# Inverse root of the RMS norms by logarithm and exponential in place of square root and reciprocal

### What does this kernel compute?

```python
def rmsnorm(x, gain, eps=RMS_EPS):            # RMS_EPS = 1e-6
    xf = x.astype(jnp.float32)
    y = xf * lax.rsqrt(jnp.mean(xf * xf, axis=-1, keepdims=True) + eps)
    return (y * gain.astype(jnp.float32)).astype(x.dtype)

for l in range(DEPTH):                        # DEPTH = 2
    hn = rmsnorm(h, norm_gain[l])
    proj = hn @ w_in[l]
    ...
    h = h + jnp.concatenate([do, fo], axis=-1) @ w_out[l]
out = rmsnorm(h, final_gain)                  # the x of the second block

h_ctx = modulate(rms_norm(ctx_s, g_mix_pre[layer]), csh_a, csc_a)
h_lat = modulate(rms_norm(x, g_mix_pre[layer]), sh_a, sc_a)
mix = token_mixer(h_lat, ...)
x = x + gt_a * rms_norm(mix, g_mix_post[layer])
h_ffn = modulate(rms_norm(x, g_ffn_pre[layer]), sh_f, sc_f)
ffn = conv_ffn(h_ffn, ...)
x = x + gt_f * rms_norm(ffn, g_ffn_post[layer])
```

### What does the change do?

The square root with its fused scale and epsilon on ScalarE and the reciprocal on VectorE go. In their place VectorE makes mean plus epsilon from the sum of squares (one instruction on 128x1 to 128x4 numbers), ScalarE takes the logarithm, and then, after a wait for it, the exponential of minus half of it. VectorE's instruction stands in its list where the reciprocal stood, and ScalarE waits for it. The epsilon column and its memset go.

```diff
 def statistics(tag, tiles, ready, cols, junk):          # ScalarE
...
                     e.activation(junk[0:r, :], x, ACT.Square, accum_out=cols[0:r, i:i + 1]).then_inc(*squared.mark((tag, i)))
-                e.wait_ge(*squared.at((tag, len(tiles) - 1)))
-                e.activation(cols[0:r, :], cols[0:r, :], ACT.Sqrt, scale=1.0 / D, bias=EPS[0:r, :]).then_inc(*root.mark(tag))
+                e.wait_ge(*mean_sq.at(tag))
+                e.activation(cols[0:r, :], cols[0:r, :], ACT.Ln).then_inc(*logged.mark(tag))
+                e.wait_ge(*logged.at(tag))
+                e.activation(cols[0:r, :], cols[0:r, :], ACT.Exp, scale=-0.5).then_inc(*rstd.mark(tag))
...
-            def inverse(tag, cols, r=128):               # VectorE
-
-                e.wait_ge(*root.at(tag))
-                e.reciprocal(cols[0:r, :], cols[0:r, :]).then_inc(*rstd.mark(tag))
+            def mean(tag, n, cols, r=128):
+
+                e.wait_ge(*squared.at((tag, n - 1)))
+                e.tensor_scalar(cols[0:r, :], cols[0:r, :], 1.0 / D, 1e-6, ALU.mult, ALU.add).then_inc(*mean_sq.mark(tag))
...
             def final_scale(p):
 
-                inverse(("fin", p), RSTD[:, 2 * p:2 * p + 2])
+                mean(("fin", p), 2, RSTD[:, 2 * p:2 * p + 2])
                 e.wait_ge(*rstd.at(("fin", p)))
...
                     r = RSTD[:, t0:t0 + 4]                # the two groups at the end, ScalarE
-                    e.wait_ge(*end_v.at(("sum", t0)))
-                    e.activation(r, r, ACT.Sqrt, scale=1.0 / D, bias=EPS).then_inc(*root.mark(("end", t0)))
+                    e.wait_ge(*end_v.at(("ms", t0)))
+                    e.activation(r, r, ACT.Ln).then_inc(*logged.mark(("end", t0)))
+                    e.wait_ge(*logged.at(("end", t0)))
+                    e.activation(r, r, ACT.Exp, scale=-0.5).then_inc(*rstd.mark(("end", t0)))
```

More of the change, by code:

```diff
@@ L155, in build @@
         LG = SM[:, 54:62]
-        EPS = SM[:, 62:63]
         B1 = COLS[:, 32:56].rearrange("p (a k) -> p a k", a=3)
@@ L506, in build @@
         tile_in = [count(f"tile_in{i}") for i in range(9)]
-        squared, root, logged, rstd = count("squared"), count("root"), count("logged"), count("rstd")
+        squared, mean_sq, logged, rstd = count("squared"), count("mean_sq"), count("logged"), count("rstd")
         scaled, fill_tr, fill_hi, fill_lo, fill_tb = count("scaled"), count("fill_tr"), count("fill_hi"), count("fill_lo"), count("fill_tb")
@@ L1353, in mixer @@
                     e.wait_ge(*logged.at(("ret", h)))
-                    e.activation(tw, tw, ACT.Exp, scale=-0.5).then_inc(*logged.mark(("ret", h, 1)))
+                    e.activation(tw, tw, ACT.Exp, scale=-0.5).then_inc(*rstd.mark(("ret", h)))
                     if h < 3:
@@ L1456, in ffn @@
                     r = RSTD[:, t0:t0 + 4]
-                    e.wait_ge(*end_v.at(("sum", t0)))
-                    e.activation(r, r, ACT.Sqrt, scale=1.0 / D, bias=EPS).then_inc(*root.mark(("end", t0)))
+                    e.wait_ge(*end_v.at(("ms", t0)))
+                    e.activation(r, r, ACT.Ln).then_inc(*logged.mark(("end", t0)))
+                    e.wait_ge(*logged.at(("end", t0)))
+                    e.activation(r, r, ACT.Exp, scale=-0.5).then_inc(*rstd.mark(("end", t0)))
             e.wait_ge(*const_in[0].at("all"))
-            e.wait_ge(*lam_v.at("eps"))
             norm(0)
@@ L1527, in norm_scale @@
                 r = NM if t0 == 8 else 128
-                inverse((l, p), RSTD[:, t0:t0 + n], r)
+                mean((l, p), n, RSTD[:, t0:t0 + n], r)
                 e.wait_ge(*rstd.at((l, p)))
@@ L1778, in out @@
                     if l == 1 and q == 1:
-                        inverse("ctx", RSTD[:, 16:18])
+                        mean("ctx", 2, RSTD[:, 16:18])
                         e.wait_ge(*rstd.at("ctx"))
@@ L1808, in lat_scale @@
             def lat_scale(p):
-                inverse(("lat", p), RSTD[:, 8 + 2 * p:10 + 2 * p])
+                mean(("lat", p), 2, RSTD[:, 8 + 2 * p:10 + 2 * p])
                 e.wait_ge(*rstd.at(("lat", p)))
@@ L1988, in mixer @@
                     tw = T4.rearrange("p a b -> p (a b)")
-                    e.wait_ge(*logged.at(("ret", h, 1)))
+                    e.wait_ge(*rstd.at(("ret", h)))
                     e.scalar_tensor_tensor(OH, OH, 0.5, tw, ALU.mult, ALU.mult).then_inc(*oh_v.mark((h, 0)))
@@ L2030, in fourier @@
                 for t0 in (0, 4):
-                    inverse(("mix", t0), RSTD[:, t0:t0 + 4])
+                    mean(("mix", t0), 4, RSTD[:, t0:t0 + 4])
                     e.wait_ge(*rstd.at(("mix", t0)))
@@ L2038, in fourier @@
                         e.tensor_tensor(x, x, XL[:, t % 4, :], ALU.add).then_inc(*mix_v.mark(("add", t)))
-                    inverse(("mix2", t0), RSTD[:, 8 + t0:12 + t0])
+                    mean(("mix2", t0), 4, RSTD[:, 8 + t0:12 + t0])
                     e.wait_ge(*rstd.at(("mix2", t0)))
@@ L2091, in ffn @@
                     e.tensor_tensor(r, r, RSTD[:, 8 + t0:12 + t0], ALU.add).then_inc(*end_v.mark(("sum", t0)))
-                    inverse(("end", t0), r)
+                    e.wait_ge(*end_v.at(("sum", t0)))
+                    e.tensor_scalar(r, r, 1.0 / D, 1e-6, ALU.mult, ALU.add).then_inc(*end_v.mark(("ms", t0)))
                     e.wait_ge(*rstd.at(("end", t0)))
@@ L2101, in ffn @@
                             e.tensor_tensor(XLf[:, t, hv], XLf[:, t, hv], y, ALU.add).then_inc(*end_v.mark(("add", t, half)))
-            e.memset(EPS, 1e-6).then_inc(*lam_v.mark("eps"))
             e.memset(ones, 1.0)
```

### What did one profiled run look like?

How to read it: one execution, slowest core, us unless ns; L and a number is a source line. 1 busy time by engine, 2 the same in 40 slices (tenths; PEclk the granted TensorE clock), 3 DMA queues, 4 the chain that set the end, 5 groups by cost and what they waited for, 6 DMA issues and landing times. The chain is left out here.

```text
span 3245.5 us, 43272 instructions
## 1 busy us (share of the span) xinstructions
PE 2927.5 (90%) x17652; PEld 2495.8 (77%) x17652; DVE 1552.8 (48%) x2763; ACT 1019.4 (31%) x1818; POOL 168.8 (5%) x262
## 2 busy tenths in 40 slices
PE   6888999998988899999988889989967999999994
PEld 5777778886887778778877868878866888887884
DVE  4656554445245455545553545533235444444334
ACT  5333333233143323333332532222223222222222
POOL 1000000000011000000001110000000000000000
PEclk9999999999998999999997989999988999999997
DMA  4211222211222222232213221132221111111122
GB/s 121 51 51 51 66 51 53 58 42 53 100 78 44 50 51 66 60 57 78 42 46 115 98 70 41 39 112 72 66 85 50 49 46 46 52 46 46 46 87 82
DMA packets 207043, 204.12 MB, mean 63 GB/s; under 512 B 7462, under 2 KB 181862, under 8 KB 206846
## 3 DMA queue, kind: packets, MB, share of 16 engines
q1 hardware_dynamic: 187920, 136.36, 16.5%
q0 software_dynamic: 18928, 65.00, 5.5%
HBM read 168.76 MB, written 32.58 MB: 62 GB/s over the span
## 5 line engine op out<-in xcount | busy, mean ns | idle before, releaser
L550 PE MATMUL PS<-AH,WH 128*128 128x344 f32 (+2 forms) x2608 | 995.0, 382 | 45.7 <-DVE AL L1541 20.9
L550 PE MATMUL PS<-AL,WH 128*128 128x344 f32 (+2 forms) x2608 | 923.5, 354 | 0.0
L550 PE MATMUL PS<-AH,WL 128*128 128x344 f32 (+2 forms) x2608 | 920.7, 353 | 0.0
L550 PEld LDWEIGHTS PS<-AH,WH 128*128 128x128 f32 x2608 | 499.7, 192 | 130.2 <-issue 32.0
L550 PEld LDWEIGHTS PS<-AL,WH 128*128 128x128 f32 x2608 | 500.8, 192 | 51.1 <-issue 1.9
L550 PEld LDWEIGHTS PS<-AH,WL 128*128 128x128 f32 x2608 | 498.8, 191 | 44.4
L1498 DVE TENSOR_TENSOR WL<-W,WH 128x1024 fp32r<-128x1024 f32 x200 | 244.4, 1224 | 473.9 <-ACT WH L1054 473.6
L550 PE MATMUL PS<-WH,AH 128*128 128x256 f32 (+1 forms) x1280 | 421.4, 329 | 21.3 <-DVE AL L2081 7.2
L550 PE MATMUL PS<-WH,AL 128*128 128x256 f32 (+1 forms) x1280 | 419.5, 328 | 0.0
L550 PE MATMUL PS<-WL,AH 128*128 128x256 f32 (+1 forms) x1280 | 419.4, 328 | 0.0
L1054 ACT ACTIVATE WH<-W 128x1024 fp32r<-128x1024 f32 x200 | 210.2, 1052 | 420.3 <-PE PS L550 385.9
(11 more groups left out here) (283 smaller groups left out, 3037.2 us busy)
## 6 DMA issues: line engine op xcount, KB each, us to landing
W<-in_w_in SPq DMA_DIRECT2D x94, 512.0 KB, 8.1
W<-in_w_ada SPq DMA_DIRECT2D x48, 512.0 KB, 3.7
W<-in_w_up SPq DMA_DIRECT2D x44, 512.0 KB, 3.8
W<-in_w_out SPq DMA_DIRECT2D x24, 512.0 KB, 3.4
W<-in_w_down SPq DMA_DIRECT2D x22, 512.0 KB, 3.7
R<-s_xs POOLq DMA_DIRECT2D x16, 512.0 KB, 7.0
W<-in_k_dft SPq DMA_DIRECT2D x16, 512.0 KB, 3.5
s_adap<-AST POOLq DMA_DIRECT2D x48, 128.0 KB, 8.0
```

Source lines behind the costliest of these rows:

```text
L550: return e.matmul(out, lhsT, rhs, start=start, stop=stop, skip_group_check=True)
```

### How long did it take before?

| | us |
|---|---|
| median of 3 runs | 3247.34 (3240.32 to 3249.2) |
| profiled execution, its own time | 3247.34 |
| span of the profile | 3245.5 |
| PE busy | 2927.5 (90%) |
| DVE busy | 1552.8 (48%) |
| ACT busy | 1019.4 (31%) |
| POOL busy | 168.8 (5%) |

### What was predicted before the run?

TensorE was taken to bound most of the span but to wait at the norms for a ScalarE and VectorE chain. The stretches' added times summed to about 46 us, giving 3292 us, range 3276 to 3308.

### Faster or slower?

Slower: a run takes 1.2% more time than it did.

The kernel with the change took 3285.22 us in the median (3280.98 to 3286.2) beside 3246.92 us for the kernel before: a ratio of 1.0118, 95% interval 1.0101 to 1.0137, so 38.3 us slower.

A forecast was written before the change was run, and what follows sets the result against it.

The forecast's parts named there:

- Two loads for each group: In each of the 25 norm groups on ScalarE, logarithm and exponential each load a table, 1.283 us a load.
- another norm of the kernel: The retention norm, where a logarithm followed by an exponential already loads a table every time.
- The cost of a group: On ScalarE, about 3.17 us replaces 0.30 us: 2.87 us more, or 2.65 us where the reciprocal's 0.19 us goes too.
- mixer's end: Four groups in series where the mixer ends: 1.35 + 2.87 + 2 x 2.65 = 9.5 us added.
- first layer's start, to the first product: Four groups before the first product: 10.2 us, less 3.83 us ScalarE waited for a weight load, 6.4 us added.
- second layer's start: Norm groups of the second layer, partly hidden behind TensorE: about 7 us added.
- six serial groups between the blocks: Six groups become serial on ScalarE ahead of the context product, about 2.45 us each: 14.7 us added.
- two later ones there: Two later groups between the blocks: 5.4 us added, making 20 us there in all.
- kernel's end: Two groups at the end of the kernel, the second's first load hidden: about 2.9 us added.
- VectorE's small operation behind the first load: In each group VectorE's new small operation hides behind ScalarE's first table load.
- Little of which later slack can take back: Of about 46 us added, later slack recovers little, since TensorE is busy throughout what follows.

### Why was the prediction right in direction and about 7 us too high in size?

The main cause of the 38.3 us is the table loads of ScalarE. A logarithm and an exponential that follow one another take a load of 1.283 us each, and 25 norms now do that on a chain for which TensorE waits. With a function of the exponential's table in the logarithm's place, and everything else left as changed, these loads vanished (31 in all instead of 81, beside 42 before the change) and the kernel took 3246.17 us, a ratio of 0.9999 to the kernel before. The direction was right for the reason that the forecast gave. Its sum of 46 us was too high, since every term of it was too large, by 5.9 us in all.

**Two loads for each group.** The forecast read them off another norm of the kernel, in which logarithm and exponential already paid one load each time. That held: 50 loads, where six had been paid for the root. On this the Trainium skill, "ScalarE: Activation LUTs", section "What ACT_TABLE_LOAD costs", states about 1283 ns for the load, and the trace has 1283; the about 1380 ns of drain that it adds for every switch do not show, as two loads and two operations took 3.02 us in the chain. On the same page of the Trainium skill, the section "Table sets: the hidden batching unit" counts one load for a logarithm followed by an exponential, since one set holds both; here the trace shows two for every pair. In both, the measurement decides.

**The cost of a group.** Forecast were 3.17 us for loads and operations; measured were 3.02 us in the chain of the mixer's end, since the small logarithm and exponential took 0.205 us each and not the 0.30 us that the root took. Were all 25 groups in a chain, these 0.15 us would make 3.8 us, an estimate. The root read its epsilon from a column; with an epsilon column as bias the logarithm took 0.29 us as well.

**The stretches.** Forecast and measured, in microseconds of the profiled executions:

| stretch | forecast | measured |
|---|---|---|
| first layer's start, to the first product | 6.4 | 5.9 |
| second layer's start | 7 | 4.7 |
| six serial groups between the blocks | 14.7 | 13.2 |
| two later ones there | 5.4 | 4.7 |
| mixer's end | 9.5 | 8.8 |
| kernel's end | 2.9 | 2.7 |
| sum | 45.9 | 40.0 |
| elsewhere | 0 | 1.9 + 2.8 - 4.0 + 0.9 |

The terms of 7 us and of 2.45 us for each of the six serial groups were set down without their working; they missed by most, and the rest of the excess goes with the cost of a group. The change in the mixer's end and the kernel's end alone took 3259.51 us, 13.3 us over the kernel before, beside the 12.4 us forecast for the two. The traces differ by 41.5 us and the medians by 38.3 us, because of the executions that were profiled: the changed kernel's was 3.6 us above its median, that of the kernel before 0.4 us.

**VectorE's small operation behind the first load.** The forecast let it hide there for good. In the mixer's end it did. At the start of the second layer it did not: VectorE makes the mean only after an addition that waits for TensorE, ScalarE stood idle for 3.56 and 5.00 us until then, and the second load came behind it. With the mean folded into the logarithm, and so no wait, the kernel took 3275.19 us, some 10 us less than the change (the intervals of the two overlap), and the second layer's start lost nothing. The wait costs that much only together with the loads: without the loads ScalarE waited 35.9 us for the means, and the time was that of the kernel before.

**"Little of which later slack can take back".** The forecast held that next to nothing of its sum would be made good later, as TensorE is busy throughout what follows. That reason did not hold as it stands: from 1889 to 2175 us TensorE was busy for 268.85 of 286 us, and a transfer of 12.33 us stood in the chain. In this stretch, which holds no changed group, 4.0 us came back. But no run shows that it was slack which took up the loads: with no loads in the norms 3.2 us came back there, and with the change in the mixer's end and the kernel's end alone, and so no changed group up to there, 1.5 us. Part of the 4.0 us is two transfers that stand in the chain of waits:

```profile
2180.35 4.49 DMA s_os<-R
...
2190.16 11.43 DMA R<-in_k_gpost
```

These took 4.89 and 12.33 us in the kernel before, 1.3 us more; in the three runs of other variants (the tangent in the logarithm's place, the mean folded in, the six groups alone) they took 2.95 to 4.33 and 11.21 to 12.11 us, so that the kernel before had the longest of both. Another part goes with TensorE's clock, as by 1920 us 2.8 of the 4.0 us had come back. The table of stretches, first of the kernel before and then of the changed one, at the same matmuls (columns: us, busy time of PE, PEld, DVE, ACT and POOL, granted clock, DMA share, GB/s):

```profile
1880.00:1889.00 9.00, 6.43 (x49) 6.17 (x50) 5.87 (x11) 5.97 (x10) 4.92 (x10) 0.95 0.51 151
1889.00:1892.00 3.00, 3.00 (x9) 2.38 (x8) 1.11 (x3) 0.00 (x0) 0.00 (x0) 0.58 0.96 328
```

```profile
1913.00:1922.00 9.00, 6.08 (x49) 5.90 (x50) 5.57 (x11) 6.12 (x11) 5.18 (x10) 1.00 0.51 141
1922.00:1925.00 3.00, 3.00 (x14) 2.43 (x15) 1.55 (x3) 0.00 (x0) 0.00 (x0) 1.00 0.93 321
```

After nine microseconds in which TensorE was busy for about two thirds of the time in both, the kernel before ran most of the next three at the lower of the two levels (a mean of 0.58), the changed one at the full 2.4 GHz. These three variants ran the same three microseconds at a mean of 0.58 to 0.61, the one with all 50 loads and no wait at 0.61: so the changed kernel's profile was the odd one there, and the loads alone do not make it so. Why the clock fell in four and not in one is not settled.

The other long stretches scatter as much. In the second layer's attention 2.8 us were added, beside -1.0 us with the root left there and 0.8 us without loads; the context's norm, which stands in it, added nothing (TensorE was 15.4 us late before and after it). From the first product to the end of the first layer it was 1.9 us, beside 5.0 us in the kernel with the change in the mixer's end and the kernel's end alone, which has no changed group there at all. So the 1.9 us are not shown to be a cost of the change, and the 4.7 us at the second layer's start, which was 1.6 us shorter than before in the kernel with the root left there, is good to some 2 us. All that lies outside the forecast's sum comes to 1.5 us more, not less: on balance nothing was taken back.

### What carries over to other kernels?

Before a function on ScalarE is exchanged for two others, look in the trace at what the automatic table loads do where these two already stand side by side: a 0.2 us operation on a few columns can bring 1.28 us with it every time, and on a serial chain that is paid in full, as in the mixer's end, where 3.02 us stood in place of some 0.5 us. Load counts and chains give a good sum stretch by stretch, here 46 us where these stretches took 40.0 us more, and the whole kernel 38 us. A difference of a few us in a single stretch of one trace is not yet an effect: where the same instructions ran, up to 5 us came and went. A scale and bias that ScalarE takes along in its own operation spare a hand-over to an engine that is held up elsewhere in its list.

### What was not expected of the hardware?

A table load that stands ahead of an operation with a wait runs ahead of the wait: at 914.78 us the load of the logarithm's table ran at once, and the logarithm itself waited 3.56 us longer for VectorE. So such a wait hid the first load of a pair, and not the second, which came behind it. And runs whose instructions are the same in a stretch differ there by 1 to 5 us of a span of 3250, part of it in microseconds that TensorE spends at the lower clock.
